# Projecting the second prompt tile ahead of the cache stream, with homes of their own for the sample's queries

## The chip, the cores and the metric

One Trainium2 chip, all 8 cores, each with its own share of the batch: one prompt stream of 2048 frames and four sample streams of 32 new frames with 4096 cached ones. The cores don't talk to each other. The metric is the device time of the slowest core, in microseconds (us); lower is better.

## The reference

One layer of a streaming encoder over two request groups with the same weights:

```python
h = rmsnorm(x, norm_g);  z = h @ w_in        # 2792 columns, split into
c_q, c_kv, k_pe, gate_a, q_b, k_b, v_b, q_idx, k_idx, w_idx, gate_b
# group A: latent attention over ckv (128) and a rotary key (32), 8 heads
q = rmsnorm(c_q) @ w_uq;  q_pe = rope(q[..., 64:]);  q_lat = q[..., :64] @ w_uk
o_a = softmax(mask((q_lat @ ckv.T + q_pe @ kpe.T) / sqrt(96))) @ ckv
# group B: an indexer picks 256 keys of each query
score = sum_h(relu(q_idx_h @ k_idx.T / 8) * w_idx_h);  sel = top_k(score, 256)
o_b = softmax(q_b @ k_b[sel].T / 8 + bias) @ v_b[sel]
y = rmsnorm(x + concat(o_a @ w_uv * silu(gate_a), o_b * silu(gate_b)) @ w_out)
```

The masks are causal by chunks of 64 frames. It returns y of both groups and the new ckv, kpe, k, v and kidx rows.

## The kernel before, in words

A core works on 17 tiles of 128 query rows: the sample S (4 streams of 32 rows), then prompt tiles 0 to 15. Nothing is gathered: the threshold of the 256 best scores is found by 19 halvings per row (place_bisect; VectorE counts 40% of the row at L1368, ScalarE the rest at L1625, three small VectorE steps at L1375 to L1382 move the threshold), and a mask of -30000 is added to the logits of the others. Prompt tiles 0 and 1 have at most 256 keys and need no indexer.

The stretches in order of time:

- Setup, to 66 us: w_in is loaded and converted; VectorE ends with constants and zeroed pads (`dve_setup`).
- The sample's projection, then its indexer: 8 blocks of 512 cached keys and a narrow one with the 32 new keys. A block has 4 transfers (kidx: a key load by SyncE, a cast on GpSimd into `kib` at L1711, 4 transposes at L872, a copy on VectorE into `kic` at L1290) and 8 steps of dot (D, TensorE, L893), ReLU (R, ScalarE, L1612) and sum (A, VectorE, L1309 and L1312). `kic` lies in KT[:, 0:4] and in mb.
- The sample's halvings and its mask.
- The stream: 132 units of attention of the sample over its caches, loaded and cast on the way. It waits for the mask.
- The ramp and the prompt stages: stage j holds the second attention of tile j ("d"), the first of tile j+1 ("m"), the halvings of j+1, and the projection and indexer of j+2. The ramp in front has the m attention of tile 0, the output steps of S (place_comb) and the projection of tile 1.

A projection (`place_proj`) is, on TensorE: hT (8 transposes of the normalised rows hb), groups g0 to g5 (8 matmuls each at L769; g4 only with an indexer), kT (6 transposes of the latent queries and the new keys), ql0, ql1, qpe (query matrices), qb, qi, qp (transposes). Each has its readers on ScalarE, VectorE and GpSimd, and stores on SyncE. `place_proj(target, i, a, z, nxt)` also loads x of tile nxt and normalises it into hb.

The order of instructions on each engine is fixed when the program is built. `plan(target)` walks through a model of the five engines: whenever an engine is free it takes, of the steps whose conditions are met, the one with the smallest target. There are two plans: all ahead of the stream is one, all behind it the other; the stream lies between, with an order of its own. A step of TensorE other than attention takes one of PSUM banks 5, 6 and 7 and gives it back when its reader (table READ) is done:

```python
if en == "PE" and bank_use(s_) is not None:
    use, reader, key = bank_use(s_)
    b = min((x, b) for b, x in bank_at.items() if x is not None and x <= now)[1]
    bank_of[use], bank_prev[use] = b, bank_had[b]
    bank_had[b], bank_at[b], held[reader] = key, None, b
```

The reader of kT is VectorE's copy into cqT and KT (L1227, L1231). For tile 0 it waits for the sample's last dot, as KT holds the indexer's keys until then.

Of the kernel before, what the change touches and what calls it, by code (L numbers as in the profile page):

```python
# [71 lines left out]
def build_once(known):  # L72
# [34 lines left out]
    ident_b = sb("ident_b", [128, 128], BF16)  # L107
    ident_f = sb("ident_f", [128, 128], F32)
    mdiag = sb("mdiag", [128, 128], BF16)
# [19 lines left out]
    hb = sb("hb", [128, 1024], BF16)  # L129
    mix = sb("mix", [128, 1024], BF16)  # L130
    mixT = sb("mixT", [128, 8, 128], BF16)
    hT = sb("hT", [128, 8, 128], BF16)
# [5 lines left out]
    gt = sb("gt", [128, 512], F32)  # L138
    qpeT_r = [sb("qpeT%d" % j, [128, 8, 128], BF16) for j in range(2)]
    qbT_r = [sb("qbT%d" % j, [128, 4, 128], BF16) for j in range(3)]  # L140
# [37 lines left out]
    gT = [KT[:, 10 + j, 0:3, :] for j in range(4)]  # L178
    kib = [KT[:, 14 + j, :, :].rearrange("p a (b c) -> p a b c", b=2) for j in range(2)]

# [15 lines left out]
    S = "s"  # L196
# [3 lines left out]
    def T(i):  # L200

        if i == S:
            return dict(sga=sga_r[1][:], sgb=sgb_r[1][:], sc=sc[:], mb=mb[:], qlatT=qlatT_r[1][:], qpeT=qpeT_r[1][:],
                        cos=cos_s[:], sin=sin_s[:], o=o_s, r0=0, x=xs)
        return dict(qbT=qbT_r[i % 3][:], sga=sga_r[i % 3][:], sgb=sgb_r[i % 3][:], sc=sc_r[i % 2], mb=mb_r[i % 2],
                    qlatT=qlatT_r[i % 2][:], qpeT=qpeT_r[i % 2][:],
                    cos=cos_p[:, i, :], sin=sin_p[:, i, :], o=o_p, r0=i * 128, x=xp[i * 128:(i + 1) * 128, :])
# [5 lines left out]
    def before2(i):  # L213

        return None if i in (S, 0) else S if i == 1 else i - 2

    def before3(i):

        return None if i in (S, 0, 2) else S if i == 1 else i - 3

# [112 lines left out]
    def after(en, s_):  # L333
# [32 lines left out]
        if k == "c":  # L366
# [48 lines left out]
            elif name == "kT":  # L415
                P("kT", i), P("qpe", p)
                if i == 0:
                    out.append(("PE", ("D",) + last_idx[S]))
# [244 lines left out]
    place_bisect(target, S, 100.0, 180.0)  # L663
    place_proj(target, 0, 100.0, 180.0, 1)
    plan(target)
# [36 lines left out]
    length = lambda chain: sum(parts(s_)["PE"] for s_, _ in chain if s_[0] in ("qk", "pv"))  # L702
    spread(target, 0.0, 30.0, *att(0, "m"))
    place_comb(target, S, 0.0, 10.0, 30.0)
    place_proj(target, 1, 0.0, 30.0, 2)
    t = 30.0
    for j in range(NT):
# [36 lines left out]
    def pe_setup(pe):  # L744
        e = pe.e
        pe.wait_ge(*at("ident_f"))
        pe.wait_ge(*at("wq_scaled"))
        for q in range(4):
            for j in range(4):
                h, jc = 2 * q + j // 2, j % 2  # L750
                last = e.matmul(bank(q)[0:64, j * 128:(j + 1) * 128], lhsT=wq[jc][:, h * 96:h * 96 + 64], rhs=ident_f[:], start=True, stop=True)
            last.then_inc(sig("pe_set", "ps_uqT", q), 1)
        for q in range(2):
            for j in range(4):
                h = 4 * q + j
                last = e.matmul(bank(4 + q)[0:64, j * 128:(j + 1) * 128], lhsT=wq[q][:, 768 + j * 64:832 + j * 64], rhs=ident_f[:], start=True, stop=True)
            last.then_inc(sig("pe_set", "ps_ukT", q), 1)
        pe.wait_ge(*at("uqT"))
        pe.wait_ge(*at("ukT"))
        for q in range(4):  # L760
            for j in range(4):
                h, jc = 2 * q + j // 2, j % 2
                last = e.matmul(bank(q)[:, j * 128:(j + 1) * 128], lhsT=uqT[:, h, jc * 128:(jc + 1) * 128], rhs=ukT[:, h, :], start=True, stop=True)
            last.then_inc(sig("pe_set", "ps_wcomb", q), 1)
# [327 lines left out]
    def dve_setup(ve):  # L1092
# [48 lines left out]
        e.memset(qbTs[0:64, 4:8, :], 0.0)  # L1141
        for j in range(2):
            e.memset(qpeT_r[j][32:64, :, :], 0.0)
            last = e.memset(qpeT_r[j][64:128, :, :], 0.0)
# [31 lines left out]
    def dve_c(ve, name, i):  # L1176
# [45 lines left out]
        elif name == "kT":  # L1222
# [4 lines left out]
            e.tensor_copy(out=cqT[:].rearrange("p a b -> p (a b)"), in_=src[:, 0:256]).then_inc(sig("dve_proj", "cqT", i), 1)  # L1227
            if i == 0:
                ve.wait_ge(*at("ps_idx", last_idx[S]))
# [421 lines left out]
    def pool_setup(po):  # L1651
        e = po.e
        e.memset(ident_b[:], 1.0).then_inc(sig("pool_set", "ones_b"), 1)
        po.wait_ge(*at("ones_b"))
        e.affine_select(out=ident_b[:], in_=ident_b[:], pattern=[[-1, 128]], compare_op=ALU.is_equal, fill=0.0, base=0,
                        channel_multiplier=1).then_inc(sig("pool_set", "ident_b"), 1)
        e.memset(ident_f[:], 1.0).then_inc(sig("pool_set", "ones_f"), 1)
        po.wait_ge(*at("ones_f"))
        e.affine_select(out=ident_f[:], in_=ident_f[:], pattern=[[-1, 128]], compare_op=ALU.is_equal, fill=0.0, base=0,
                        channel_multiplier=1).then_inc(sig("pool_set", "ident_f"), 1)  # L1660
        po.wait_ge(*at("smallc"))
        convert_w(po, 1)
# [313 lines left out]
```

## Time and profile before

| what | us |
|---|---|
| timed runs | 1470.19, 1487.87, 1466.81; median 1470.19 |
| profiled execution | 1463.61 |
| span of its slowest core (core 3) | 1462.0 |
| spans of the 8 cores | 1445.2 to 1462.0 |
| TensorE matmuls busy | 1124.5 (77%) |
| ScalarE busy | 1027.7 (70%) |
| VectorE busy | 979.7 (67%) |

The span is that of the slowest core from its first to its last instruction; the profiled execution's own time is 1.6 us more. Windows and timelines below are of this core and count from the span's start. "PE" is TensorE, "DVE" VectorE, "ACT" ScalarE, "POOL" GpSimd, "SP" SyncE. Busy shares are averages over stretches with different limits.

### The profile page before, as it was taken

The numbers are of one execution on the slowest core, as the hardware profiler recorded it, in microseconds if no ns is written. First come the engines' busy times: TensorE is split into PE (matmuls) and PEld (weight loads), VectorE is DVE, ScalarE is ACT, GpSimd is POOL, SyncE is SP. The second block draws the span as 40 slices with busy tenths as digits, with TensorE's granted clock in tenths as the row PEclk, the third lists the DMA queues.
The fourth block names the chain that finished last, engine by engine and source line by source line (L and its number), as shares of the span: only waits on it lengthen the run. The fifth ranks groups of instructions, "written<-read, shape, count | busy, mean of one in ns | idle before, by whom it ended". The sixth has DMA issues, their size and how long they took to land.

```text
span 1462.0 us, 28958 instructions; the slowest of 8 cores (1445.2 to 1462.0 us)
## 1 busy us (share of the span) xinstructions
PE 1124.5 (77%) x7908; PEld 555.1 (38%) x7908; DVE 979.7 (67%) x2981; ACT 1027.7 (70%) x1952; POOL 193.2 (13%) x390
## 2 busy tenths in 40 slices
PE   3166510799899687787979888898889898998876
PEld 3032210577655332333333434343434343433332
DVE  2457677433357876768686888878787878877641
ACT  1045556555556665766868898898988989899874
POOL 2462110344310000000000000000000010000000
PEclk9576555899999776968777999899998999979799
DMA  8641200676321100101010101101010010100000
GB/s 227 230 157 57 69 1 0 197 232 203 103 70 53 51 30 22 51 1 51 2 50 1 51 16 37 43 9 47 9 44 6 10 45 1 49 1 16 1 15 15
DMA packets 61725, 83.17 MB, mean 57 GB/s; under 512 B 19200, under 2 KB 39424, under 8 KB 61568
## 3 DMA queue, kind: packets, MB, share of 16 engines
q1 hardware_dynamic: 61568, 81.33, 17.8%
q8 instruction: 68, 1.11, 0.3%
q14 instruction: 89, 0.73, 0.2%
HBM read 68.15 MB, written 13.09 MB: 56 GB/s over the span
## 4 chain that ended last, share of the span: by engine, by line
PE 55%; ACT 17%; issue 11%; DVE 9%; DMA 3%; SPq 2%; POOL 1%; DVEq 0%; ACTq 0%; POOLq 0%
PE psx L769 10%; ACT sb_mb L1625 7%; PE psx L968 6%; PE psx L966 6%; ACT sb_P L1633 4%; PE psx L884 4%; PE psx L863 4%; ACT sb_rr L1612 3%; PE psx L1020 3%; PE psx L955 3%; PE psx L1013 3%; PE psx L956 3%; DMA sb_cf<-w_in 2%; DVE sb_sc L1312 2%; PE psx L991 2%
## 5 line engine op out<-in xcount | busy, mean ns | idle before, releaser
L1633 ACT ACTIVATE sb_P<-psx 128x512 bf16<-128x512 f32 x676 | 411.6, 613 | 164.2 <-PE psx L941 58.0
L1625 ACT ACTIVATE sb_mb<-sb_sc,sb_bis 128x2464 bf16<-128x2464 f32 (+14 forms) x285 | 289.6, 1016 | 44.6 <-DVE sb_bis L1382 36.0
L1612 ACT ACTIVATE sb_rr<-psx,sb_wabs 128x512 f32<-128x512 f32 (+4 forms) x376 | 248.3, 666 | 54.9 <-PE psx L893 25.1
L1312 DVE SCALAR_TENSOR_TENSOR sb_sc<-sb_rr,sb_wsgn,sb_sc 128x512 f32<-128x512 f32 (+4 forms) x329 | 227.6, 692 | 42.1 <-ACT sb_rr L1612 34.7
L1368 DVE TENSOR_SCALAR_CACHE_REDUCE sb_mb<-sb_sc,sb_bis 128x1664 bf16<-128x1664 f32 (+14 forms) x285 | 227.2, 797 | 9.7 <-issue 0.2
L769 PE MATMUL psx<-sb_w_in_b,sb_hT 128*128 128x512 bf16 (+2 forms) x800 | 184.4, 380 | 17.5 <-ACT sb_hT L1529 6.2
L884 PE MATMUL psx<-sb_KT,sb_qiT 64*128 64x512 bf16 (+3 forms) x304 | 119.7, 399 | 41.6 <-ACT sb_rr L1612 34.7
L1671 POOL TENSOR_TENSOR sb_stt<-sb_stt,sb_cst 128x1 f32<-128x1 f32 (+1 forms) x51 | 31.7, 622 | 832.8 <-DVE sb_stt L1269 611.9
L1013 PE MATMUL psx<-sb_KA_ckv,sb_P 128*128 128x129 bf16 x1088 | 109.0, 225 | 29.1 <-ACT sb_P L1633 27.2
L966 PE MATMUL psx<-sb_qbT,sb_KT 64*128 64x512 bf16 x272 | 121.5, 447 | 11.3 <-DVE sb_mb L1390 10.5
L968 PE MATMUL psx<-sb_I,sb_mb 128*128 128x512 bf16 x266 | 120.5, 453 | 0.0
L955 PE MATMUL psx<-sb_qlatT,sb_KT 128*128 128x512 bf16 x272 | 112.4, 413 | 5.9 <-ACT sb_P L1633 5.1
L769 PEld LDWEIGHTS psx<-sb_w_in_b,sb_hT 128*128 128x128 bf16 x800 | 78.1, 102 | 99.9 <-issue 41.1
L956 PE MATMUL psx<-sb_qpeT,sb_KT 128*128 128x512 bf16 x272 | 111.4, 410 | 0.0
L1013 PEld LDWEIGHTS psx<-sb_KA_ckv,sb_P 128*128 128x128 bf16 x1088 | 72.9, 99 | 90.7 <-issue 70.4
L1399 DVE COPY sb_KT<-psx 128x384 bf16<-128x384 bf16 x128 | 45.7, 358 | 79.3 <-PE psx L910 77.5
L1375 DVE SCALAR_TENSOR_TENSOR sb_bis<-sb_bis 128x1 f32<-128x1 f32 x285 | 44.7, 157 | 77.3 <-ACT sb_mb L1625 73.9
L1020 PE MATMUL psx<-sb_KA_v,sb_P 128*128 128x65 bf16 x1088 | 88.0, 209 | 9.8 <-ACT sb_P L1633 8.1
L1020 PEld LDWEIGHTS psx<-sb_KA_v,sb_P 128*128 128x128 bf16 x1088 | 65.6, 107 | 72.4 <-issue 61.4
L884 PEld LDWEIGHTS psx<-sb_KT,sb_qiT 64*128 64x128 bf16 x304 | 28.6, 94 | 163.9 <-issue 161.6
L1382 DVE SCALAR_TENSOR_TENSOR sb_bis<-sb_bis,sb_wid 128x1 f32<-128x1 f32 x285 | 62.6, 220 | 32.5 <-DVE sb_bis L1378 2.6
L1378 DVE TENSOR_SCALAR sb_bis<-sb_bis,sb_wid 128x1 f32<-128x1 f32 x285 | 61.1, 214 | 31.7 <-DVE sb_bis L1375 1.4
(231 smaller groups left out, 1828.5 us busy)
## 6 DMA issues: line engine op xcount, KB each, us to landing
sb_xb<-xp SPq DMA_DIRECT2D x32, 512.0 KB, 4.5
y_p<-sb_xb SPq DMA_DIRECT2D x16, 512.0 KB, 2.6
sb_sc<-w_in SPq DMA_DIRECT2D x12, 512.0 KB, 7.6
sb_cf<-c_kidx SPq DMA_DIRECT2D x32, 128.0 KB, 3.1
sb_cf<-c_ckv SPq DMA_DIRECT2D x16, 256.0 KB, 3.3
sb_cf<-c_k SPq DMA_DIRECT2D x16, 256.0 KB, 4.2
sb_cf<-c_v SPq DMA_DIRECT2D x16, 256.0 KB, 5.0
sb_sc<-c_ckv SPq DMA_DIRECT2D x16, 256.0 KB, 3.0
```

What stands on the lines that cost most here:

```text
L769: last = e.matmul(out[:, 0:c1 - c0], lhsT=hT[:, kc, :], rhs=w_in_b[:, kc, c0:c1], start=(kc == 0), stop=(kc == 7))
L884: e.matmul(out[:, 0:n], lhsT=qiT[r:r + 64, h // 2, :], rhs=KT[r:r + 64, 4 * c:4 * c + n // 128, 3, :], start=True, stop=True, tile_positio ...
L955: e.matmul(sv, lhsT=KT[:, f["blk"], 0, :], rhs=t["qlatT"][:, 4 * g:4 * g + 4, :], start=True, stop=False)
L966: last = e.matmul(sv, lhsT=KT[r:r + 64, f["blk"], 2, :], rhs=t["qbT"][r:r + 64, :, :], start=True, stop=not more, tile_position=(r, 0))
L968: last = e.matmul(sv, lhsT=t["mb"][:, kcol:kcol + nk] if i >= 2 else mdiag[:], rhs=I4[:], start=False, stop=(f["bias"] is None))
L1013: last = e.matmul(bank(bj)[:, co:co + 129], lhsT=pt[:, (h - 4 * g) * 128:(h - 4 * g + 1) * 128], rhs=KA_ckv[:, blk, :], start=first and (h ...
L1020: last = e.matmul(bank(bj)[:, co:co + 65], lhsT=pt[:, hl * 128:(hl + 1) * 128], rhs=KA_v[:, blk, g, :], start=first and hl == 0, stop=Fals ...
L1312: e.scalar_tensor_tensor(out=dst, in0=rr[no % 2][:, 0:n], scalar=wsgn[:, h:h + 1], in1=dst, op0=ALU.mult, op1=ALU.add).then_inc(sig("dve_i ...
L1368: e.tensor_scalar(out=t["mb"][:, 0:nd], in0=t["sc"][:, 0:nd], scalar1=bis[:, 0:1], scalar2=None, op0=ALU.is_ge, op1=ALU.add, accum_out=bis ...
L1612: e.activation(out=rr[no % 2][:, 0:n], in_=w_bank("dot", key)[:, 0:n], func=AF.Relu, scale=wabs[:, h:h + 1]).then_inc(sig("act_idx", "rr", ...
L1625: e.activation(out=t["mb"][:, nd:n], in_=t["sc"][:, nd:n], func=AF.Sign, scale=-1.0, bias=bis[:, 0:1], accum_out=bis[:, 4:5]).then_inc(sig ...
L1633: e.activation(out=Pt[no % 3][0:f["nk"], :], in_=bank(no % 2)[0:f["nk"], :], func=AF.Exp).then_inc(sig("act_att", "P", no), 1)
```

## The change

The projection of tile 1 (and the load and normalisation of x of tile 2) is put into the first plan, behind tile 0's; the ramp keeps the attention of tile 0 and the output steps of S. For that the sample's queries and gates, which shared homes with tile 1, get others: qlatT lies in KT[:, 14:16], qpeT in a third buffer of its own, the gates in the third pair. kib moves to KT[:, 12:14], and the f32 identity into mix. The load of x for the sample's output ("y", S) is put into the first plan too.

```diff
-    ident_f = sb("ident_f", [128, 128], F32)
...
+    ident_f = mix[:, 0:256].bitcast(F32)
...
-    qpeT_r = [sb("qpeT%d" % j, [128, 8, 128], BF16) for j in range(2)]
+    qpeT_r = [sb("qpeT%d" % j, [128, 8, 128], BF16) for j in range(3)]
...
-    kib = [KT[:, 14 + j, :, :].rearrange("p a (b c) -> p a b c", b=2) for j in range(2)]
+    kib = [KT[:, 12 + j, :, :].rearrange("p a (b c) -> p a b c", b=2) for j in range(2)]
+    qlatTs = KT[:, 14:16, :, :].rearrange("p a b c -> p (a b) c")
...
-            return dict(sga=sga_r[1][:], sgb=sgb_r[1][:], sc=sc[:], mb=mb[:], qlatT=qlatT_r[1][:], qpeT=qpeT_r[1][:],
+            return dict(sga=sga_r[2][:], sgb=sgb_r[2][:], sc=sc[:], mb=mb[:], qlatT=qlatTs, qpeT=qpeT_r[2][:],
...
     def before2(i):
-        return None if i in (S, 0) else S if i == 1 else i - 2
+        return None if i in (S, 0, 1) else i - 2
     def before3(i):
-        return None if i in (S, 0, 2) else S if i == 1 else i - 3
+        return None if i in (S, 0, 1) else S if i == 2 else i - 3
...
                 P("kT", i), P("qpe", p)
-                if i == 0:
+                if i in (0, 1):
                     out.append(("PE", ("D",) + last_idx[S]))
...
-    place_proj(target, 0, 100.0, 180.0, 1)
+    place_proj(target, 0, 100.0, 135.0, 1)
+    place_proj(target, 1, 135.0, 175.0, 2)
+    target[("y", S)] = 134.0
     plan(target)
...
-    spread(target, 0.0, 30.0, *att(0, "m"))
-    place_comb(target, S, 0.0, 10.0, 30.0)
-    place_proj(target, 1, 0.0, 30.0, 2)
-    t = 30.0
+    spread(target, 0.0, 16.0, *att(0, "m"))
+    place_comb(target, S, 0.0, 6.0, 20.0)
+    target.pop(("y", S))
+    t = 16.0
...
-        for j in range(2):
+        for j in range(3):
             e.memset(qpeT_r[j][32:64, :, :], 0.0)
             last = e.memset(qpeT_r[j][64:128, :, :], 0.0)
...
             e.tensor_copy(out=cqT[:].rearrange("p a b -> p (a b)"), in_=src[:, 0:256]).then_inc(sig("dve_proj", "cqT", i), 1)
-            if i == 0:
+            if i in (0, 1):
                 ve.wait_ge(*at("ps_idx", last_idx[S]))
```

## Rows read from the trace of the kernel before

**Rows 1.** The page's head and its 40 slices of the span, tenths.
```profile
span 1462.0 us, 28958 instructions; the slowest of 8 cores (1445.2 to 1462.0 us)
...
PE   3166510799899687787979888898889898998876
...
PEclk9576555899999776968777999899998999979799
```

**Rows 2.** Windows: stretch, length, busy us (instructions) by engine, granted clock, DMA share.
```profile
116.00:131.00 15.00, 11.64 (x92) 5.08 (x90) 9.79 (x17) 7.22 (x12) 4.80 (x9) 0.95 0.27 75
...
142.00:176.00 34.00, 19.47 (x152) 7.07 (x144) 22.26 (x36) 16.41 (x25) 6.93 (x10) 0.50 0.18 42
...
404.00:440.00 36.00, 33.89 (x244) 19.00 (x245) 17.84 (x58) 19.62 (x38) 6.62 (x15) 0.95 0.23 74
```

**Rows 3.** Timeline of VectorE at the end of its setup: start, length, instruction.
```profile
61.75 0.91 DVE L1143 MEMSET sb_qpeT<- 32x1024 bf16 x1 [0.25 <-issue]
...
66.18 0.15 DVE L1180 TENSOR_SCALAR sb_stt<-sb_stt 128x1 f32<-128x1 f32 x1
```

**Rows 4.** Timeline of TensorE and VectorE around the first prompt tile's projection.
```profile
103.58 0.48 DVE L1309 TENSOR_SCALAR sb_sc<-sb_rr,sb_wsgn 128x512 f32<-128x512 f32 x1
...
114.63 3.33 PE L769 MATMUL psx<-sb_w_in_b,sb_hT 128*128 128x512 bf16 x8
...
118.22 1.90 PE L769 MATMUL psx<-sb_w_in_b,sb_hT 128*128 128x512 bf16 x8
...
126.93 0.22 PE L803 MATMUL psx<-sb_ident_b,sb_kb_bt 128*128 128x128 bf16 x1
...
132.18 0.49 DVE L1309 TENSOR_SCALAR sb_sc<-sb_rr,sb_wsgn 128x512 f32<-128x512 f32 x1 [1.50 <-ACT sb_rr L1612]
...
185.48 0.41 DVE L1231 COPY sb_KT<-psx 128x512 bf16<-128x512 bf16 x1
```

**Rows 5.** Timeline of the indexer's steady blocks, one transfer and two dots.
```profile
140.35 0.58 PE L872 MATMUL psx<-sb_ident_b,sb_KT 128*128 128x128 bf16 x4 [1.20 <-POOL sb_KT L1711]
141.04 0.42 DVE L1290 COPY sb_KT<-psx 128x512 bf16<-128x512 bf16 x1 [0.51 <-PE psx L872]
...
141.62 0.63 PE L893 MATMUL psx<-sb_KT,sb_qiT 64*32 64x512 bf16 x8 [0.68 <-DVE sb_KT L1290]
142.39 1.27 ACT L1612 ACTIVATE sb_rr<-psx,sb_wabs 128x512 f32<-128x512 f32 x2 [3.96 <-PE psx L893]
...
143.22 1.20 PE L893 MATMUL psx<-sb_KT,sb_qiT 64*32 64x512 bf16 x8 [0.98 <-ACT sb_rr L1612]
...
174.66 0.63 PE L893 MATMUL psx<-sb_mb,sb_qiT 64*32 64x512 bf16 x8 [0.68 <-DVE sb_mb L1290]
```

**Rows 6.** Timeline of the last, narrow dots (32 keys per sample).
```profile
184.27 0.56 PE L893 MATMUL psx<-sb_nkT,sb_qiT 64*32 64x32 bf16 x8 [0.42 <-ACT sb_rr L1612]
...
184.65 0.64 ACT L1612 ACTIVATE sb_rr<-psx,sb_wabs 128x32 f32<-128x32 f32 x2 [0.17 <-DVE sb_sc L1312]
...
185.08 0.21 PE L893 MATMUL psx<-sb_nkT,sb_qiT 64*32 64x32 bf16 x4 [0.25 <-ACT sb_rr L1612]
```

**Rows 7.** Timeline of the first tile's query rotation, then one halving's period.
```profile
192.77 0.28 DVE L1168 TENSOR_TENSOR sb_rt<-psx,sb_cos_pt 128x128 f32<-128x128 f32 x1
...
194.31 0.48 DVE L1174 TENSOR_TENSOR sb_qpe_b<-sb_rt 128x128 bf16<-128x128 f32 x1
...
198.76 2.35 ACT L1625 ACTIVATE sb_mb<-sb_sc,sb_bis 128x2464 bf16<-128x2464 f32 x1 [1.02 <-DVE sb_bis L1382]
...
201.31 0.16 DVE L1375 SCALAR_TENSOR_TENSOR sb_bis<-sb_bis 128x1 f32<-128x1 f32 x1 [0.56 <-ACT sb_mb L1625]
...
202.22 2.35 ACT L1625 ACTIVATE sb_mb<-sb_sc,sb_bis 128x2464 bf16<-128x2464 f32 x1 [1.01 <-DVE sb_bis L1382]
```

**Rows 8.** Groups by line in 404 to 432 us: busy us, mean ns.
```profile
L769 PE MATMUL psx<-sb_w_in_b,sb_hT 128*128 128x512 bf16 (+2 forms) x56 | 11.8, 357 | 0.0
...
L811 PE MATMUL psx<-sb_cqT,sb_wcomb_b 128*128 128x128 bf16 x16 | 1.2, 218 | 0.5 <-ACT sb_hT L1529 0.4 <-DVE sb_KT L1231 0.2
```

More of the change, by code:

```diff
@@ L750, in pe_setup @@
                 h, jc = 2 * q + j // 2, j % 2
-                last = e.matmul(bank(q)[0:64, j * 128:(j + 1) * 128], lhsT=wq[jc][:, h * 96:h * 96 + 64], rhs=ident_f[:], start=True, stop=True)
+                last = e.matmul(bank(q)[0:64, j * 128:(j + 1) * 128], lhsT=wq[jc][:, h * 96:h * 96 + 64], rhs=ident_f, start=True, stop=True)
             last.then_inc(sig("pe_set", "ps_uqT", q), 1)
@@ L755, in pe_setup @@
                 h = 4 * q + j
-                last = e.matmul(bank(4 + q)[0:64, j * 128:(j + 1) * 128], lhsT=wq[q][:, 768 + j * 64:832 + j * 64], rhs=ident_f[:], start=True, stop=True)
+                last = e.matmul(bank(4 + q)[0:64, j * 128:(j + 1) * 128], lhsT=wq[q][:, 768 + j * 64:832 + j * 64], rhs=ident_f, start=True, stop=True)
             last.then_inc(sig("pe_set", "ps_ukT", q), 1)
@@ L1656, in pool_setup @@
                         channel_multiplier=1).then_inc(sig("pool_set", "ident_b"), 1)
-        e.memset(ident_f[:], 1.0).then_inc(sig("pool_set", "ones_f"), 1)
+        e.memset(ident_f, 1.0).then_inc(sig("pool_set", "ones_f"), 1)
         po.wait_ge(*at("ones_f"))
-        e.affine_select(out=ident_f[:], in_=ident_f[:], pattern=[[-1, 128]], compare_op=ALU.is_equal, fill=0.0, base=0,
+        e.affine_select(out=ident_f, in_=ident_f, pattern=[[-1, 128]], compare_op=ALU.is_equal, fill=0.0, base=0,
                         channel_multiplier=1).then_inc(sig("pool_set", "ident_f"), 1)
```

## The prediction

> **What bounds the kernel now.** I read the page first [rows 1]. TensorE is busy 80 to 90% of most slices from the eighth on; before that lie slices with almost none (the sixth and seventh, 183 to 256 us), where the sample's threshold is halved 19 times. So there are three regimes, and an edit is worth what its own regime charges. Up to 186 us the sample's indexer runs, block after block of 512 cached keys; then the halvings; then, behind the mask, the stream over the caches (265 to 403 us); then the prompt stages. These follow one another: the halvings need all scores, the stream waits for the mask. So every microsecond added ahead of the stream is paid in full, unless it lies in another engine's wait.
>
> The windows say what each regime is short of [rows 2]. In 142 to 176 us nobody is busy: TensorE 19.5 of 34 us, VectorE 22.3, ScalarE 16.4, at a granted clock of 0.50 (1.2 GHz). That is a chain of hand-overs, not a full engine. In 404 to 440 us TensorE is busy 33.9 of 36 us at 0.95: there TensorE is the bound, and work taken away is time gained.
>
> **Setup.** A third padded qpeT home means two more memsets at the end of VectorE's setup. The four present ones take 66.18 - 61.75 = 4.4 us, one behind the other, and the sample's first norm step starts right behind them [rows 3]. They are on the path: 4.4 / 2 = **+2.2 us**. The identity moved into mix and the smaller aliases cost nothing: the same instructions on other addresses, and kib only trades columns of KT with qlatTs, whose users never meet.
>
> **What leaves the ramp.** The second tile's projection is five groups of 8 matmuls and 44 matmuls of up to 256 columns (hT 8, kT 6, qb 4, ql 16, qpe 2, qp 8). In 404 to 432 us the 56 group matmuls took 11.8 us [rows 8]; 40 of them are this tile's (16 are the third tile's): 11.8 x 40/56 = 8.4 us. The 16 of ql took 1.2 us, so 44 take 3.3. Together 11.7. With TensorE at 94% of its window nearly all of it comes back. Bounds: 8 (a third of it turns into waits of the sample's output chain) and 14 (the 2.1 us of idle time goes as well). I take **-12 us**. What is late next is again TensorE, with the third tile's groups, whose rows hb are ready.
>
> **Where it goes.** Not beside the halvings, whatever the target times say. The planner takes for an idle engine whatever is ready, the smallest target first; targets order only what competes. The first tile's projection had its target at 100 to 180, behind every dot, and the trace has its groups at 114.63 and 118.22 and its last key transpose at 126.93, in the middle of the indexer [rows 4]. The second tile's x is normalised just behind it, so its groups will go right behind 127 us, among the dots of the fourth block.
>
> Cost there: from the first sum of the second block (103.58) to the first of the fourth (132.18) are 28.6 us for two blocks with the first tile's projection among them [rows 4]; two steady blocks take 22.0 (below). So a projection added 6.6 us, with three banks to rotate in. The second finds one bank taken (below) and will be slower. On TensorE alone it is 11.7 us at the high clock; a group took 3.33 us at 114.63 and 1.90 at 118.22, so at the low clock up to 20. Bounds 5 and 20; I take **+10 us**, nearer to the measured 6.6.
>
> TensorE's clock needs a word. In 116 to 131 us, with the projection among the dots, the granted clock was 0.95; in 142 to 176, without, 0.50 [rows 2]. The Trainium skill (TensorE: Matmul & The Clock Gate, "What's actually happening") says that half rate is what an array gets by default and that activity lifts it. By that rule the added groups would warm their own surroundings, and the trace agrees for the first tile; it is the ground of the fourth case below.
>
> **The bank.** Dots, key transposes and all projection steps share PSUM banks 5, 6 and 7; a step holds its bank until its reader is done. The kT step is special: its copy into KT waits for the sample's last dot, since KT's first tiles hold the indexer's keys. The planner knows no cost of holding, so kT of the first tile was placed as soon as it could be: its transposes end at 126.93, its copy runs at 185.48 [rows 4]. One bank stands still for 58 us, and the dots alternate in two. The change makes the same condition hold for the second tile (`if i in (0, 1)`), and kT(1) will be ready some 15 to 20 us behind kT(0), when TensorE idles between dots; its copy must wait besides for qpe(0), which comes after kT(0)'s copy. So **from about the fifth block on two banks stand still and one is left**. The waits themselves delay nobody on VectorE (the order puts both copies behind the last sums); it is TensorE that waits, at each dot, for the ReLU of the dot before.
>
> With one bank a dot costs the whole round trip. Dot at 141.62, its ReLU at 142.39, and the dot that takes the bank back at 143.22: 1.60 us [rows 5]. A key transfer: transposes at 140.35, copy at 141.04, the next user of the keys at 141.62: 1.27. A block is 8 dots and 4 transfers: 8 x 1.60 + 4 x 1.27 = 17.9 us. Now it is (174.66 - 141.62) / 3 = 11.0. Three periods (fifth to seventh block) add 3 x 6.9 = 20.6. The eighth block and the narrow last one now take from 174.66 to 185.75 (last ReLU: 185.08 + 0.38 + 0.29), 11.1 us. A narrow round trip is 184.27 to 184.65 to 185.08, 0.81 us [rows 6]. So 8 x 1.60 + 8 x 0.81 = 19.3, 8.2 more. Together **+29 us**. Bounds: 0 if kT(1) lands behind the last dot; 36 if the block before is caught too. Nothing hides it: the chain of blocks is the path.
>
> The Trainium skill (Perfetto Trace Analysis, "Matmuls") wants independent groups to rotate through different banks, so that one is emptied while the next is filled. By that rule the change takes away the last rotation there is.
>
> **In the halvings.** After the last dot come, for the second tile, kT, ql0, ql1, qpe and qp. A halving takes 202.22 - 198.76 = 3.46 us, ScalarE's part in front; VectorE waits 0.56 us of it for ScalarE [rows 7]. The plain copies (0.4 to 0.7 us) nearly fit in that. The rotation, six instructions from 192.77 to 194.79 = 2.0 us, does not: 2.0 - 0.56 = 1.5. With the copies' excess **+1.7 us**; bounds 0 and 5.
>
> **Queues.** SyncE now also issues, ahead of the stream, the x row blocks of the third tile and of the sample's output (0.5 MB each) and the tile's stores. The DMA share there is 0.18 [rows 2], and the key loads run four transfers ahead. Zero, at most 3 us, if a store that waits for ckv_f stands before a key load that is needed. GpSimd gets three more short jobs per projection; it waits for TensorE most of that time. In the ramp they are missing, at no gain. Behind the stream the order changes only in the ramp.
>
> **Sum.** 2.2 + 10 + 29 + 1.7 - 12 = +31 us. The profiled execution took 1463.6 us (1.6 above its span), so 1494.6. The lowest of the three timed runs is 3 us above it, the median 6.6. I give **1497 us**.
>
> **Rivals.**
> 1. The bank is not held: kT(1) comes behind the last dot, say because its g3 or g0 readers are late in the order. Then 2.2 + 10 + 1.7 - 12 = +2: 1466 us. For it: kT(1) needs five groups, and each needs a bank from the two. Against: after the fourth block the order leaves TensorE idle 43% of the time in 142 to 176 [rows 2], and kT(1) needs only its own tile's steps.
> 2. The other side, faster: the projection vanishes wholly in the indexer's waits, as the change intends, and the ramp's 12 us are gained. The bank then must not matter. From which point: as soon as projection plus holding cost under 8 us. With them at 0: 2.2 + 1.7 - 12 = -8, 1456 us. For it: 14.5 us of TensorE's time idle in 142 to 176 [rows 2]. Against: they are waits in a chain, and the order on TensorE is fixed, so a group between two dots delays the second.
> 3. Worse: g0(1) holds its bank for its own chain (ScalarE, VectorE, GpSimd, VectorE), so the fourth block too runs in one bank, with groups at the low clock between its dots. +20 for the projection and 36 for the bank: +48, 1512 us.
> 4. The clock: the added groups lift it to 0.95 through the fourth and fifth block; dots shorten and the projection costs 5, the bank 25. +22, 1486 us.
>
> **Chances.** Forecast (near 1497, itself 1486 to 1508) 0.57; no holding 0.13; faster 0.05; worse 0.10; clock 0.15. Two per cent, about what a measurement of this kernel can tell from no change, is 29 us, so the forecast sits on the line: I give a little over half of it to slower, with the worse case 0.55 in all; within 2% 0.42; faster by more than 2% 0.03, since 29 us are more than the whole projection. The range runs from 1472 to 1513: below it is the case without holding and the faster one, above it a part of the worse.
>
> **What would show it.** In the changed profile: the second tile's groups (L769) between 127 and 165 us; no group of it behind the stream; after them single dots 1.6 us apart, never two at once, and blocks 18 us apart; last sum of the sample near 227 us rather than 186; halvings still 3.46 us, one or two of them near 5; from the stream's end to the third tile's first group some 12 us less. Wrong it would be if blocks stay at 11 us (then rival 1 or 2), or if the ramp gives back under 8.

## The result

| | before | after |
|---|---|---|
| median, us | 1469.32 (4 runs, 1466.81 to 1487.87) | 1495.78 (4 runs, 1492.28 to 1496.98) |
| profiled execution, us | 1463.61 | 1496.47 |
| span of the slowest core, us | 1462.0 (core 3) | 1494.9 (core 7) |

The ratio after to before is **1.018, 95% interval 1.016 to 1.021**: slower, and clear of no change; whether by 2% or a little less the interval leaves open. The same kernel was run once more beside the kernel before (12 below): 1.021 (1.018 to 1.024). Ratios leave out single executions that were disturbed on one die, which is why the median of experiment 2 below is high against its ratio.

The page after: the head and the 40 slices (37.4 us each) that answer to [rows 1].

```profile
span 1494.9 us, 28958 instructions; the slowest of 8 cores (1482.4 to 1494.9 us)
...
PE   3067532069999786878888888898979898998876
...
PEclk8577655579999978778695998999999999979798
```

TensorE has the same work (1131.3 us busy against 1124.5). The slices with almost none, in which the threshold is halved, were the sixth and seventh; now they are the seventh and eighth, and the work behind them begins a slice later. So the loss lies ahead of the stream. Windows say what it looks like (columns as in [rows 2]):

```profile
142.00:165.00 23.00, 16.18 (x84) 6.05 (x84) 10.90 (x25) 8.15 (x15) 5.07 (x12) 0.64 0.12 34
...
190.00:213.00 23.00, 9.15 (x64) 3.42 (x64) 9.45 (x16) 6.87 (x10) 2.45 (x4) 0.50 0.22 61
...
451.00:487.00 36.00, 35.42 (x245) 18.60 (x242) 21.98 (x61) 20.09 (x38) 4.48 (x9) 0.95 0.19 66
```

In the first stand four of the second tile's five groups, at a mean granted clock of 0.64 over the window. In 190 to 213 us, behind all groups of the second tile, TensorE is busy 9.2 of 23 us (40%), ScalarE 6.9, VectorE 9.5, each less than in the steady stretch of [rows 2] (57% on TensorE). In the ramp TensorE is busy 35.4 of 36 us, where it was 33.9.

**The ledger.** The same marks were read in both traces: the first sum of each block on VectorE, the first step behind the last sum (BATCH_NORM_STATS, start of the halvings), the mask, the first step of VectorE that writes the sample's gated attention output (behind the stream), the end. Each column is of the slowest core; the last gives the difference of the medians of all eight cores, from the same two traces.

| stretch | before | after | difference | forecast | median of 8 cores |
|---|---|---|---|---|---|
| start to first sum of the first block | 89.58 | 94.97 | +5.4 | +2.2 | +4.4 |
| to that of the third | 26.83 | 26.91 | +0.1 | 0 | +0.1 |
| third to fifth | 26.78 | 44.34 | +17.6 | +10 | +16.7 |
| fifth block to the halvings | 43.32 | 66.33 | +23.0 | +29 | +23.0 |
| halvings, to the mask | 75.17 | 76.35 | +1.2 | +1.7 | +1.2 |
| stream, to the sample's output | 141.6 | 142.4 | +0.8 | 0 | +0.2 |
| rest | 1058.7 | 1043.6 | -15.1 | -12 | -7.7 |
| sum | 1462.0 | 1494.9 | +32.9 | +30.9 | +38.9 |

(Medians of the parts do not add up exactly to that of the whole.) Against this pair of executions the forecast's total is right within 2 us. The medians of the timed runs lie 26.5 us apart, and 30.3 in the repetition (12).

The first and the last row depend on the core. In the trace of before, core 3, the slowest, took 1058.7 us behind the stream, the other seven 1048.5 to 1051.3: in 900 to 1400 us its granted clock was 0.91, theirs 0.94 or 0.95. The first sum comes at 87.7 to 91.2 us on the cores of before and at 90.3 to 95.0 on those of after. So neither +5.4 nor -15.1 is the change alone; below they are taken from more traces. The stretches in the rows of +17.6 and +23.0 differ by at most 1.4 us from core to core within either trace. The whole, +38.9 on the median core, is large because the cores of before were early in this one execution; over the four executions of 12 and those of before run beside them the difference is 29.9 us.

The marks of before on which these rows rest, first sums of the third and the fifth block and the start of the halvings:

```profile
116.41 0.48 DVE L1309 TENSOR_SCALAR sb_sc<-sb_rr,sb_wsgn 128x512 f32<-128x512 f32 x1
...
143.19 0.49 DVE L1309 TENSOR_SCALAR sb_sc<-sb_rr,sb_wsgn 128x512 f32<-128x512 f32 x1 [1.72 <-ACT sb_rr L1612]
...
186.51 4.94 DVE L1347 BATCH_NORM_STATS2 sb_bst<-sb_sc 128x6 f32<-128x458 f32 x9
```

The setup, VectorE's timeline, answering to [rows 3]:

```profile
63.15 0.91 DVE L1146 MEMSET sb_qpeT<- 32x1024 bf16 x1 [0.25 <-issue]
...
68.97 0.91 DVE L1147 MEMSET sb_qpeT<- 64x1024 bf16 x1 [0.25 <-issue]
69.91 0.15 DVE L1183 TENSOR_SCALAR sb_stt<-sb_stt 128x1 f32<-128x1 f32 x1
```

Six memsets take 69.91 - 63.15 = 6.8 us where four took 4.4; the norm step comes 3.7 us later than before, and 1.4 of that lie ahead of the memsets.

The groups of the second tile on TensorE, the last transposes of kT of tile 0 (132.98) and tile 1 (172.29), and the third tile's first group in the ramp (456.80):

```profile
132.98 0.22 PE L806 MATMUL psx<-sb_ident_b,sb_kb_bt 128*128 128x128 bf16 x1
...
137.58 2.50 PE L772 MATMUL psx<-sb_w_in_b,sb_hT 128*128 128x416 bf16 x8 [1.37 <-ACT sb_hT L1532]
...
146.86 3.60 PE L772 MATMUL psx<-sb_w_in_b,sb_hT 128*128 128x512 bf16 x8
...
154.95 3.60 PE L772 MATMUL psx<-sb_w_in_b,sb_hT 128*128 128x512 bf16 x8
...
159.96 1.27 PE L772 MATMUL psx<-sb_w_in_b,sb_hT 128*128 128x328 bf16 x8 [0.19 <-ACT sb_rr L1615]
...
162.09 1.89 PE L772 MATMUL psx<-sb_w_in_b,sb_hT 128*128 128x512 bf16 x8 [0.63 <-ACT sb_kv_f L1568]
...
172.29 0.31 PE L806 MATMUL psx<-sb_ident_b,sb_kb_bt 128*128 128x128 bf16 x1
...
456.80 1.39 PE L772 MATMUL psx<-sb_w_in_b,sb_hT 128*128 128x416 bf16 x7
```

The five groups are spread over 26 us, with four, three and one dots between the first four. Two take 3.60 us, where tile 0's in [rows 4] took 1.90 to 3.33. Two of the four dots between g0 (137.58) and g1 (146.86), with the VectorE steps at whose end the banks of these two groups are given back (kpe_f and sga):

```profile
142.88 0.62 PE L896 MATMUL psx<-sb_mb,sb_qiT 64*32 64x512 bf16 x4 [1.07 <-ACT sb_rr L1615]
144.49 0.61 PE L896 MATMUL psx<-sb_mb,sb_qiT 64*32 64x512 bf16 x4 [0.99 <-ACT sb_rr L1615]
...
144.13 0.16 DVE L1177 TENSOR_TENSOR sb_kpe_f<-sb_rt 128x16 f32<-128x16 f32 x1
...
151.32 0.69 DVE L1215 SCALAR_TENSOR_TENSOR sb_sga<-sb_gt,psx 128x512 bf16<-128x512 f32 x1 [1.95 <-ACT sb_gt L1546]
```

Here, too, single dots are 1.61 us apart. kT(0) holds one bank; g0 holds a second until 144.3, and g1 one from 146.9 to 152.0.

What the first and second kT filled is read much later. First sums of the third and the fifth to eighth block, then the two copies into KT and the start of the halvings, on VectorE (answers to the sums of [rows 4] and their 185.48):

```profile
121.88 0.48 DVE L1312 TENSOR_SCALAR sb_sc<-sb_rr,sb_wsgn 128x512 f32<-128x512 f32 x1
...
166.22 0.48 DVE L1312 TENSOR_SCALAR sb_sc<-sb_rr,sb_wsgn 128x512 f32<-128x512 f32 x1 [0.70 <-ACT sb_rr L1615]
...
178.29 0.49 DVE L1312 TENSOR_SCALAR sb_sc<-sb_rr,sb_wsgn 128x512 f32<-128x512 f32 x1 [1.71 <-ACT sb_rr L1615]
...
196.53 0.49 DVE L1312 TENSOR_SCALAR sb_sc<-sb_rr,sb_wsgn 128x512 f32<-128x512 f32 x1 [1.72 <-ACT sb_rr L1615]
...
214.43 0.49 DVE L1312 TENSOR_SCALAR sb_sc<-sb_rr,sb_wsgn 128x512 f32<-128x512 f32 x1 [1.72 <-ACT sb_rr L1615]
...
231.76 0.41 DVE L1234 COPY sb_KT<-psx 128x512 bf16<-128x512 bf16 x1
...
232.55 4.94 DVE L1350 BATCH_NORM_STATS2 sb_bst<-sb_sc 128x6 f32<-128x458 f32 x9
...
241.31 0.41 DVE L1234 COPY sb_KT<-psx 128x512 bf16<-128x512 bf16 x1
```

kT(0) is written at 132.98 and read at 231.76: one bank stands for 99 us. kT(1) is written at 172.29 and read at 241.31: a second one, from late in the fifth block on. The sixth and the seventh block are 18.24 and 17.90 us long, and from the eighth's first sum to the halvings (232.55) 18.1, with one bank left. Two dots and the ReLU between, TensorE and ScalarE (answers to [rows 5]):

```profile
178.33 0.61 PE L896 MATMUL psx<-sb_mb,sb_qiT 64*32 64x512 bf16 x4 [0.99 <-ACT sb_rr L1615]
179.10 0.69 ACT L1615 ACTIVATE sb_rr<-psx,sb_wabs 128x512 f32<-128x512 f32 x1 [0.92 <-PE psx L896]
...
179.93 0.61 PE L896 MATMUL psx<-sb_mb,sb_qiT 64*32 64x512 bf16 x4 [0.99 <-ACT sb_rr L1615]
```

Single dots, 179.93 - 178.33 = 1.60 us apart. Before, dots came in pairs.

The halvings (ScalarE's count, answering to [rows 7]):

```profile
245.00 2.35 ACT L1628 ACTIVATE sb_mb<-sb_sc,sb_bis 128x2464 bf16<-128x2464 f32 x1 [0.73 <-DVE sb_bis L1385]
...
249.58 2.35 ACT L1628 ACTIVATE sb_mb<-sb_sc,sb_bis 128x2464 bf16<-128x2464 f32 x1 [2.14 <-DVE sb_bis L1385]
...
253.65 2.35 ACT L1628 ACTIVATE sb_mb<-sb_sc,sb_bis 128x2464 bf16<-128x2464 f32 x1 [1.62 <-DVE sb_bis L1385]
...
257.10 2.35 ACT L1628 ACTIVATE sb_mb<-sb_sc,sb_bis 128x2464 bf16<-128x2464 f32 x1 [1.01 <-DVE sb_bis L1385]
```

Two periods near 4.6 and 4.1 us, where the second tile's rotation stands, then 3.45 again.

### The profile page after: what moved, and what is told of

It reads as the page before. It is cut to its first block, busy times and chain, and to the rows that moved or that the text cites. A ratio compares the mean times of both kernels' runs of the same rounds, so it can differ in the third digit from the quotient of the medians.

```text
span 1494.9 us, 28958 instructions; the slowest of 8 cores (1482.4 to 1494.9 us)
## 1 busy us (share of the span) xinstructions
PE 1131.3 (76%) x7908; PEld 558.1 (37%) x7908; DVE 982.7 (66%) x2983; ACT 1026.5 (69%) x1952; POOL 192.0 (13%) x390
## 4 chain that ended last, share of the span: by engine, by line
PE 52%; ACT 17%; issue 12%; DVE 11%; DMA 4%; SPq 2%; POOL 1%; DVEq 1%; ACTq 0%; POOLq 0%
PE psx L772 10%; ACT sb_mb L1628 7%; PE psx L971 6%; PE psx L969 6%; ACT sb_rr L1615 4%; ACT sb_P L1636 4%; PE psx L887 4%; PE psx L866 4%; PE psx L1023 3%; PE psx L1016 3%; PE psx L958 3%; DVE sb_sc L1315 2%; PE psx L959 2%; DMA sb_cf<-w_in 2%; PE psx L994 2%
## 5 line engine op out<-in xcount | busy, mean ns | idle before, releaser
L772 PE MATMUL psx<-sb_w_in_b,sb_hT 128*128 128x512 bf16 (+2 forms) x800 | 191.9, 391 | 20.9 <-ACT sb_hT L1532 5.8
L1016 PE MATMUL psx<-sb_KA_ckv,sb_P 128*128 128x129 bf16 x1088 | 110.4, 227 | 29.4 <-ACT sb_P L1636 26.5
```

The source lines that it names most:

```text
L772: last = e.matmul(out[:, 0:c1 - c0], lhsT=hT[:, kc, :], rhs=w_in_b[:, kc, c0:c1], start=(kc == 0), stop=(kc == 7))
L1016: last = e.matmul(bank(bj)[:, co:co + 129], lhsT=pt[:, (h - 4 * g) * 128:(h - 4 * g + 1) * 128], rhs=KA_ckv[:, blk, :], start=first and (h ...
```

## The experiments

Each ratio is to runs of the kernel before taken beside it. "Blocks" are distances of first sums, on the slowest core as in the ledger. The "median core" is the median of an execution's eight spans, averaged over the executions that enter the ratio, less the same of the kernel before beside them. It moves less from one execution to the next than the slowest core does, and tells small effects apart.

| kernel | median, us | ratio to before, 95% | median core, us | fifth block's first sum - third's | later blocks | halvings start at |
|---|---|---|---|---|---|---|
| before | 1466 to 1469 | 1 | | 26.8 | 11.0 | 186.5 |
| after | 1495.8 | 1.018 (1.016-1.021) | see 12 | 44.3 | 12.1, then 18 | 232.6 |
| 1 hold kT(1) | 1472.0 | 1.004 (1.002-1.006) | +9.4 | 44.2 | 11.0 | 207.8 |
| 2 one bank less, before | 1515.8 | 1.024 (1.018-1.029) | +37.0 | 34.8 | 17.9 | 224.7 |
| 3 hold tile 1 | 1452.5 | 0.991 (0.988-0.994) | -9.7 | 28.2 | 11.0 | 189.7 |
| 4 hold both tiles | 1448.1 | 0.988 (0.984-0.992) | -16.8 | 19.7 | 9.6 | 178.8 |
| 5 hold kT(0), kT(1) | 1461.5 | 0.997 (0.996-0.998) | -1.8 | 34.5 | 10.8 to 11.4 | 197.9 |
| 6 hold kT(0), before | 1461.3 | 0.998 (0.994-1.001) | -6.6 | 25.1 | 9.6 | 182.1 |
| 7 as 4, pads early | 1444.2 | 0.984 (0.981-0.987) | -24.9 | 19.7 | 9.6 | 170.2 |
| 8 tile 1 and kT(0), pads early | 1445.9 | 0.984 (0.980-0.987) | -23.6 | 25.7 | 9.6 | 172.6 |
| 9 before, pads early | 1464.8 | 0.999 (0.996-1.002) | -4.9 | 27.3 | 11.0 | 184.6 |
| 10 after, five banks | 1456.8 | 0.991 (0.989-0.993) | -10.8 | 26.9 | 9.6 to 10.2 | 189.4 |
| 11 as 3, five banks, pads early | 1450.5 | 0.987 (0.982-0.992) | -16.8 | 20.8 | 9.9 to 10.2 | 182.4 |
| 12 after again | 1499.1 | 1.021 (1.018-1.024) | +29.9 | 44.5 | 12.1, then 18 | 232.3 |

**1. Only the second tile's kT waits for the last dot.** Its groups stay where they are among the dots; its bank isn't held.

```diff
@@ after(), step P @@
+            if name == "kT" and i == 1:
+                out.append(("PE", ("D",) + last_idx[S]))
```

> The changed kernel with one condition more: kT of the second tile may not go before the sample's last dot. Its groups stay where they are, among the dots. Bank theory: only kT(0) still holds a bank, so the blocks behind the groups go back from 18 us to 11 us and the two last ones from 19.2 to 11.1; the changed kernel's trace puts that at 0.9 + 14.1 + 8.1 = 23 us: 1496 - 23 = 1473 us. Rival (the single dots, 1.6 us apart, come from the low clock and from where the projection's steps stand in TensorE's order, not from a held bank): 1496 us, blocks stay at 18 us.

1471.96 us, 24 less than after. First sums of the fifth, sixth and seventh block:

```profile
164.28 0.49 DVE L1314 TENSOR_SCALAR sb_sc<-sb_rr,sb_wsgn 128x512 f32<-128x512 f32 x1 [0.70 <-ACT sb_rr L1617]
...
175.25 0.48 DVE L1314 TENSOR_SCALAR sb_sc<-sb_rr,sb_wsgn 128x512 f32<-128x512 f32 x1 [1.72 <-ACT sb_rr L1617]
...
186.52 0.49 DVE L1314 TENSOR_SCALAR sb_sc<-sb_rr,sb_wsgn 128x512 f32<-128x512 f32 x1 [1.72 <-ACT sb_rr L1617]
```

The blocks behind the groups are 10.97 and 11.27 us apart again, and the halvings start 24.7 us earlier (207.8 against 232.6). The stretch with the groups keeps its 44 us. So the one held bank is worth 23 to 25 us, as the bank theory expected and not as its rival did, and 17 us of the loss are something else, inside the stretch with the groups.

**2. The kernel before, with one bank less.** No projection is moved; bank 5 is barred for all steps from kT(0)'s transposes to its copy, so one bank is left.

```diff
+        shut = lambda b: b == 5 and ("PE", ("p", "kT", 0)) in finished and ("DVE", ("c", "kT", 0)) not in finished
...
-                b = min((x, b) for b, x in bank_at.items() if x is not None and x <= now)[1]
+                b = min((x, b) for b, x in bank_at.items() if x is not None and x <= now and not shut(b))[1]
```

> The kernel before, with one edit: while kT(0) holds its bank, bank 5 may not be taken by anyone, so one bank is left for dots and transfers. No projection is moved. Bank theory: from 127 us on blocks take 17.9 instead of 11.0 us (four periods), the last two 19.3 instead of 11.1: up to +36 us, about 1470 + 33 = 1503 us. Rival (the slow blocks of the changed kernel come from the moved work): 1470 us.

The profiled execution took 1497.55 us, against 1463.6 of before. First sums of three neighbouring blocks:

```profile
152.51 0.48 DVE L1310 TENSOR_SCALAR sb_sc<-sb_rr,sb_wsgn 128x512 f32<-128x512 f32 x1 [1.71 <-ACT sb_rr L1613]
...
170.71 0.48 DVE L1310 TENSOR_SCALAR sb_sc<-sb_rr,sb_wsgn 128x512 f32<-128x512 f32 x1 [1.71 <-ACT sb_rr L1613]
...
188.62 0.49 DVE L1310 TENSOR_SCALAR sb_sc<-sb_rr,sb_wsgn 128x512 f32<-128x512 f32 x1 [1.72 <-ACT sb_rr L1613]
```

18.20 and 17.91 us. The forecast's price of a block in one bank (17.9) is met without any projection beside it, and a kernel that differs from before in this alone is as slow as the changed one. Its halvings start 38.2 us later than in the kernel before.

**3. The second tile's whole projection waits for the last dot**, at its first step (`name == "hT" and i == 1` in the same place).

> The changed kernel with the whole projection of the second tile (from hT on) behind the sample's last dot, so beside the halvings. Theory: bank and groups leave the indexer (-23 and about -21 us), the halvings pay some 5 us for the longer steps, the ramp keeps its gain: 1496 - 44 + 5 = 1457 us, range 1452 to 1466. Rival (the indexer's chain swallowed the projection for nothing, and its length has another cause, as the setup or the DMA queue): about 1475 to 1496. Second rival (in the halvings each step of ScalarE costs its full length, 7 us, and of VectorE too, 10 us): 1469.

1452.45 us, ratio 0.991: faster than before. Now the projection does lie beside the halvings. ScalarE there (L1630 is the halving's count, L1554 and L1579 belong to the projection):

```profile
199.51 2.34 ACT L1630 ACTIVATE sb_mb<-sb_sc,sb_bis 128x2464 bf16<-128x2464 f32 x1
...
202.64 0.60 ACT L1554 ACTIVATE sb_qb_bt<-psx 128x512 bf16<-128x512 f32 x1 [0.69 <-PE psx L774]
203.17 2.35 ACT L1630 ACTIVATE sb_mb<-sb_sc,sb_bis 128x2464 bf16<-128x2464 f32 x1
...
210.37 0.60 ACT L1579 ACTIVATE sb_qlatT<-psx 128x512 bf16<-128x512 f32 x1 [1.10 <-PE psx L816]
210.87 2.34 ACT L1630 ACTIVATE sb_mb<-sb_sc,sb_bis 128x2464 bf16<-128x2464 f32 x1
...
214.91 2.35 ACT L1630 ACTIVATE sb_mb<-sb_sc,sb_bis 128x2464 bf16<-128x2464 f32 x1 [1.61 <-DVE sb_bis L1387]
```

The counts at 199.51 and 203.17 are 3.66 us apart and those at 210.87 and 214.91 are 4.04 us apart, instead of 3.46: a reader of the projection costs 0.2 to 0.6 us of a period. From the start of the halvings to the mask are 78.2 us, 3.0 more than before. That is the price of a whole projection there (17.6 + 23 where the change put it), and the ramp keeps its gain (behind the stream the median core takes 1040.1 us, against 1050.7 before).

**4. Both tiles' projections wait** (`i in (0, 1)` in the same place): no group stands among the dots.

> The changed kernel with the projections of both tiles behind the sample's last dot. No kT holds a bank in the indexer, and no group stands between dots. Theory: against the version that holds back only the second tile, the first tile's 6.6 us leave the indexer and come back as about 5 us in the halvings; three banks instead of two help the blocks little, since ReLU and sum already follow each other at 0.85 us per dot and the transfers form a chain of their own: 1452 us, range 1445 to 1462. Rival (the halvings take no more work for free: VectorE and ScalarE each pay in full): 1465 or more.

1448.08 us. With all three banks and no groups the blocks are 9.6 us (first sums at 159.26 and 168.90): the expectation that a third bank would help the blocks little was wrong. Against kernel 3, which held the second tile only, the halvings start 10.9 us earlier and take 6.8 us more (85.0 against 78.2). So holding back the first tile's projection gains some 4 us more; this gain is that of its groups and of its held bank together, and 8 parts the two.

**5. Only the two kT wait** (`name == "kT" and i in (0, 1)`): groups among the dots, three banks.

> The changed kernel with kT of both prompt tiles behind the sample's last dot; both tiles' groups stay among the dots, now with three banks free throughout. Against the version that holds back only kT(1) (1472 us): its steady blocks should fall from 11.0 to the 9.6 us seen with three banks, -5 us in all. For the groups of the second tile, which cost that version 17 us between the third and the fifth block: if the cost comes from having two banks to rotate in, it falls to about 8, as for the first tile, and the time to 1458 us; if it comes from the order (a group in front of a dot) and the low clock, it stays: 1467 us.

1461.5 us, between the two values expected. The third to the fifth block take 34.5 us instead of 44.3, so the groups' cost does depend on the banks. But the later blocks stay near 11 us, not 9.6, though all three banks are free. The clock is not the reason: it is 0.50 in these blocks and in the 9.6 us blocks of kernel 6. The order differs: here dots come at most two at a time, there also three. That the order is the cause is not shown.

**6. The kernel before with kT(0) waiting**, the same edit for the first tile alone.

> The kernel before with kT of the first tile behind the sample's last dot, nothing else. Bank theory: three banks instead of two from 127 us on, blocks 9.6 instead of 11.0 us and the last ones about 1 shorter: -5 us, 1461 us. Rival (two banks are enough, the 9.6 us come from the moved groups): 1466 us, blocks at 11.0.

1461.3 us, ratio 0.998 (0.994 to 1.001): by the slowest core not told apart from before. In the trace the blocks are 9.6 us and the halvings start 4.4 us earlier. The median core shows the gain: 1450.1 to 1453.3 us in its six executions, against 1455.8 to 1460.2 in those of before, 6.6 us less on average where 5 were expected. It gives the price of one of three banks: 11.0 against 9.6 us a block.

**7 and 8. Both waits of 4, or tile 1 whole and kT(0), with the zeroed pads at the head of VectorE's setup.**

```diff
+        for j in range(3):
+            e.memset(qpeT_r[j][32:64, :, :], 0.0)
+            e.memset(qpeT_r[j][64:128, :, :], 0.0)
         ve.wait_ge(*at("smallc"))
```

> The version with both projections beside the halvings, and the six memsets of the qpeT homes at the head of VectorE's setup, where it waits for the first weights. If the memsets stood on the path as in the prediction (2.2 us per home), this gives 6.6 us: 1448 - 6.6 = 1441 us. Rival (GpSimd's casts or the loads behind them are late next): 1444 to 1448 us.

> As the run with both tiles beside the halvings and early memsets, but of the first tile only kT and what follows it is held back; its groups stay among the dots, with three banks. Trade: halvings about 7 us shorter (78 instead of 85), the indexer about 7 to 10 longer. Theory: even, 1441 to 1445 us. Rival (with three banks the groups cost nothing in the indexer): 1435 us.

1444.19 and 1445.91 us, both 0.984 of before: the fastest kernels of the study, 50 us under the changed one. The memsets are off the path: the first block comes 8.0 us earlier in 7 than in 4. The medians of the slowest core differ by only 4 us, which is the rival's value, but the median core is 24.9 us under before in 7 and 16.8 in 4, and that difference is 8 us too. So the gain goes through on most cores, and the slowest of eight hides a part of it: in the profiled execution of 7, core 6 took 1050.4 us behind the stream and the other seven 1032.7 to 1043.7.

8 is as good as 7, as expected: its third to fifth block take 6.0 us more and its halvings 5.8 less. With its bank not held, the first tile's projection costs about the same among the dots as beside the halvings; what hurt was the held bank.

**9. The kernel before with early pads.**

> The kernel before with its four memsets of the two qpeT homes at the head of VectorE's setup. Theory (they stand on the path, 2.2 us per home): 1466 - 4.4 = 1461.6 us. Rival (the weights' loads and GpSimd's casts are late next): 1464 to 1466 us.

1464.76 us, 0.999 (0.996 to 1.002): by the slowest core not told from no change. On that core the first sum and the halvings come 1.9 us earlier (87.73 and 184.6), on the median core the first sum 3.3. The median core's span is 1450.3 to 1454.8 us in the ten executions, against 1455.3 to 1460.4 before: 4.9 us less, near the 4.4 of the four memsets.

**10. The changed kernel with banks 2 and 3 for dots and transfers.** They serve the attention, which hasn't begun. Nothing is held back: both kT hold their banks as in the changed kernel.

```diff
-    bank_of, bank_prev, bank_had = {}, {}, {5: None, 6: None, 7: None}
+    bank_of, bank_prev, bank_had = {}, {}, {2: ("wcomb", 2), 3: ("wcomb", 3), 5: None, 6: None, 7: None}
...
+        may = lambda b, s_: b >= 5 or s_[0] in ("D", "kidx")
...
-                b = min((x, b) for b, x in bank_at.items() if x is not None and x <= now)[1]
+                b = min((x, b) for b, x in bank_at.items() if x is not None and x <= now and may(b, s_))[1]
```

> The changed kernel, nothing held back: both kT steps hold their banks as long as they do there. Dots and transfers ahead of the stream may use banks 2 and 3 as well, which the attention needs only later. Bank theory: the blocks run at 9.6 us again, the groups of the second tile cost 9 instead of 17 us: as with both kT held back, 1461 us. Rival (held banks are not the cause, the waiting copies are): 1496 us.

1456.79 us: 42 us less than the changed kernel run beside it (1499.09), with no step of the projection held back, and 4 less than expected. VectorE's first sums of the third, fifth, sixth and seventh block and the copies of kT(0) and kT(1):

```profile
122.94 0.54 DVE L1314 TENSOR_SCALAR sb_sc<-sb_rr,sb_wsgn 128x512 f32<-128x512 f32 x1
...
149.79 0.49 DVE L1314 TENSOR_SCALAR sb_sc<-sb_rr,sb_wsgn 128x512 f32<-128x512 f32 x1 [1.64 <-ACT sb_rr L1617]
...
159.42 0.49 DVE L1314 TENSOR_SCALAR sb_sc<-sb_rr,sb_wsgn 128x512 f32<-128x512 f32 x1 [1.72 <-ACT sb_rr L1617]
...
169.62 0.48 DVE L1314 TENSOR_SCALAR sb_sc<-sb_rr,sb_wsgn 128x512 f32<-128x512 f32 x1 [1.72 <-ACT sb_rr L1617]
...
187.87 0.41 DVE L1236 COPY sb_KT<-psx 128x512 bf16<-128x512 bf16 x1
...
198.11 0.41 DVE L1236 COPY sb_KT<-psx 128x512 bf16<-128x512 bf16 x1
```

The copies still wait for the last sum, and the blocks are 9.6 and 10.2 us: a held bank costs nothing when others turn. The third to the fifth block, with the second tile's groups in them, take 26.85 us on this core and up to 29.1 on others (median 28.7). TensorE's window over the groups:

```profile
131.00:150.00 19.00, 13.49 (x115) 6.02 (x113) 12.54 (x30) 10.51 (x21) 7.50 (x14) 0.97 0.29 76
```

The granted clock is 0.97 there, where the changed kernel had 0.64. Is it then the clock that made the groups cheap? The cores answer that, since their clocks differ. Over the stretch from the third to the fifth block, core 1 of the changed kernel and core 0 of this one were both granted 0.78:

```profile
119.20:163.30 44.10, 31.79 (x191) 12.84 (x189) 21.20 (x44) 18.86 (x33) 9.11 (x20) 0.78 0.20 53
...
124.20:153.30 29.10, 21.42 (x157) 9.37 (x160) 19.17 (x40) 16.27 (x30) 8.54 (x16) 0.78 0.30 85
```

At one clock the stretch still takes 44.1 us with the banks held and 29.1 with banks to spare. (The second holds less of the first tile's projection; 11 gives what it takes without the second tile's groups.) Within a kernel the clock moves it little: in the changed kernel from 44.3 to 44.5 us on the cores at 0.74 to 43.1 or 43.2 on those at 0.83, here from 29.1 at 0.78 to 26.8 or 27.0 at 0.98.

**11. All together**: tile 1 held, early pads, five banks.

> Second tile's projection beside the halvings (as in the run that holds back that tile), early memsets, and banks 2 and 3 for dots and transfers. Theory: 1452.5 - 4 (memsets) - 7 (blocks at 9.6, first tile's groups with more banks) = 1441 us. Rival (more than three banks help nothing, and holding kT(0) is harmless by then): 1446 us.

1450.45 us, a miss: neither the 1441 expected nor the rival's 1446, and not better than 7 and 8. Between the last dot (176.06) and the halvings (182.42) lie 6 us, the first block starts 2.5 us later than in 7, and the first two blocks take 30.4 us on the median core instead of 27.1; in 10, the other kernel with five banks, they take 29.9. What orders them so was not followed up. It serves as the other half of 10: without the second tile's groups the third to the fifth block take 20.8 us.

**12. The changed kernel once more**, run beside 9 to 11.

> The changed kernel as it is, beside the others on one chip: 1496 us, for the comparison with the run that has five banks.

1499.09 us. Third to fifth block 44.5 us, fifth block to the halvings 66.4, the sixth and the seventh block 18.27 and 17.92: these rows of the ledger are no accident of one execution. The first sum comes at 92.8 us on its slowest core, 2.2 us earlier than in the ledger.

## Why the prediction was right, and which of its terms were not

The time (1497 us forecast, 1495.8 measured), the place of the groups, the bank and the length of the blocks came as forecast. Two terms were mis-sized, the projection among the dots (7 to 8 us too low) and the bank (6 us too high), and their errors cancelled. That the total is so near is luck to that extent.

- **Where the projection goes: right.** Groups at 137.58 to 162.09 and kT(1) at 171.8, among the dots; target times don't place a step. Experiment 3 shows that a condition does.
- **The bank: the mechanism is right and shown from both sides** (1, 2, 10); the term was 29 and measured 23.0. Its rate was right (17.9 a block; 7.2, 6.9 and 7.8 us more for the sixth, the seventh and the last two blocks, forecast 6.9, 6.9 and 8.2), its start too early: kT(1) was done at 172.3, not 15 to 20 us but 39 us behind kT(0), so the fifth block cost 1.1 instead of 6.9.
- **The projection among the dots: the term that was mis-sized most, 10 for 17.6.** I took the first tile's 6.6 us plus the low clock. That the second tile finds one bank taken was said, but no price was put on it; the held bank was counted only for what follows. Without the groups the same stretch takes 28.2 us with two banks, 25.1 (kernel 6) with three, 20.8 with five; with them 44.2 to 44.3, 34.5 and 26.9. So on the slowest cores the groups cost **16 us with two banks, 9 with three, 6 with five**, and by the medians of the eight cores 17, 10 and 8. (The three are from neighbouring kernels whose orders differ a little.) The rows of the result show how: a group holds a bank until its reader is done, and with two banks the dots beside it have one. That is rival 3, which I gave 0.10: the mechanism came, for g0 as it said and for g1 to g5 too, and its 20 us for the projection are nearer than my 10. Only its sum (48) was too high, since the bank term behind it was 23.
- **The ramp: -12, right.** The ledger's -15.1 is in part the low clock of core 3 before. On the median core the four kernels with the projection in the ramp (before, 2, 6, 9) took 1050.7 to 1054.6 us behind the stream, the ten others 1037.4 to 1043.1; the means are 12.2 us apart. TensorE now is busy 98% of the ramp's window.
- **The setup: 2.2, right.** The third pair of memsets cost 6.8 - 4.4 = 2.4 us. The ledger's +5.4 compares two cores out of spreads of 3.5 and 4.7 us. On the median core the first sum comes at 88.9 to 90.0 us in the three kernels with four memsets at the end of the setup (before, 2, 6) and at 90.8 to 93.4 in the seven with six; the means are 2.4 us apart. Kernel 9, which takes four away, gained 4.9 us for the 4.4 that this price gives.
- **Halvings and queues: right** (+1.2 for +1.7, and 0.8 for 0). Copies fit in VectorE's wait; the rotation costs about a microsecond.
- **The clock (rival 4) was not lifted to 0.95.** In 142 to 165 us, with groups between the dots, the granted clock was 0.64; two groups took 3.60 us. With banks to spare the same steps were granted up to 0.97 (10). But it is a small part of the 16 us: on cores granted 0.78 in both kernels the stretch still took 44.1 and 29.1 us, 17 and 8.5 more than the kernels without the groups (medians 27.1 and 20.6), and between cores of one kernel the clock moved it by 1 to 2 us.
- **The rival that ended at 1466** (the bank is not held) is what experiment 1 builds: 1472 us, or 6 us more than that rival's sum, as the groups cost 17.6 and not 10.

The Trainium skill (Perfetto Trace Analysis, "Matmuls") asks that independent groups rotate through different PSUM banks, so that the emptying of one overlaps the next group's matmuls. The runs agree, and give the price: 17.9, 11.0 and 9.6 us for a block of 8 dots and 4 transfers in 1, 2 and 3 banks. Five banks gave no shorter block than three (9.6 to 10.2 us).

What stays open: why kernel 5's later blocks stay at 11 us; why the first two blocks are 3 us longer with five banks, and kernel 11 doesn't beat 7; why single cores lose some 10 us behind the stream in an execution.

## What to carry to other kernels

When a step that waits long is moved ahead, count the buffers that it holds until its reader runs, and read from the trace how long the write and the read of each lie apart: an engine that is busy 60% is no room if its outputs have no bank. A planner that knows only targets fills gaps early; if a step has to stand beside another phase, give it a condition, which here made a change that cost 1.8% into one that gained 0.9%. And where a phase leaves buffers of another unused, lending them can repair as much as a better order: two idle banks gave 42 us here, and the condition on the second tile's projection 43. And when a time is that of the slowest of eight cores, read the median core too before a small effect is called absent.

## What the runs showed of the hardware

- The cost of a group of 8 matmuls put between dependent ones was set by free banks more than by the columns it streams: its own time was 1.3 to 3.6 us, and five of them with their transposes cost 16, 9 or 6 us with two, three or five banks, and 17 against 8.5 at the same granted clock of 0.78.
- TensorE was busy 70% of the time (16.2 of 23 us) at a mean granted clock of 0.64 in the changed kernel and 71% (13.5 of 19 us) at 0.97 with five banks. The first did 84 instructions in 23 us, the second 115 of the same kinds in 19: the same busy share, made of fewer and longer instructions.
- The cores of one execution, with the same instructions, differ behind the stream: one of eight took 1058.7 us at a granted 0.91 (900 to 1400 us), the others 1048.5 to 1051.3 at 0.94 or 0.95.
- A memset of 1024 bf16 columns took 0.91 us on 32 partitions and on 64, and 0.25 us of issue lay between two of them [rows 3].
